# A hybrid encoder layer: the first head pair's keys and queries projected in the middle of the gates, two pairs' weights in one block

**Profiler page.** One profiled execution on the slowest core, in us unless ns is written; L12 is line 12 of the kernel. 1 busy time (PEld: TensorE's weight loads), 2 busy tenths in 40 slices (PEclk: granted clock), 3 DMA queues, 4 the chain that ended last, 5 costly groups with the idle time before them and its releaser, 6 DMA issues.

```text
span 1686.1 us, 33461 instructions; the slowest of 8 cores (1661.2 to 1686.1 us)
## 1 busy us (share of the span) xinstructions
PE 1449.0 (86%) x12048; PEld 758.3 (45%) x12048; DVE 985.1 (58%) x1333; ACT 906.4 (54%) x1438; POOL 92.0 (5%) x149
## 2 busy tenths in 40 slices
PE   1589999899877878999989988878899998999888
PEld 0244434355555334443435556433444343555653
DVE  3577352277776866634137677785683411567756
ACT  3454552267677545355237668654655422676754
POOL 0100131000000010002000000001001210000000
PEclk9999999899977998999989986899999999999889
DMA  6831824335576793173523468669334343354457
GB/s 164 144 109 48 146 76 99 79 68 122 131 165 194 253 193 115 38 145 81 122 41 78 114 137 220 190 248 201 113 96 88 81 106 78 76 119 96 112 164 262
DMA packets 213088, 215.37 MB, mean 128 GB/s; under 512 B 100288, under 2 KB 186304, under 8 KB 212160
## 3 DMA queue, kind: packets, MB, share of 16 engines
q1 hardware_dynamic: 174144, 173.61, 35.6%
q0 software_dynamic: 37488, 34.91, 14.4%
q10 hardware_dynamic: 1296, 4.72, 0.8%
HBM read 188.22 MB, written 44.04 MB: 138 GB/s over the span
## 4 chain that ended last, share of the span: by engine, by line
PE 63%; DVE 13%; DMA 7%; issue 7%; ACT 6%; SPq 3%; POOL 1%; DVEq 0%; ACTq 0%; POOLq 0%
PE psall L660 29%; PE psall L680 6%; PE psall L734 6%; PE psall L695 6%; DMA s_AR<-xw 3%; PE psall L719 3%; PE psall L654 2%; DMA y<-s_AR 2%; PE psall L875 2%; PE psall L841 2%; SPq L452 2%; DVE s_CH L1378 1%; DMA s_AR<-s_AR 1%; DVE s_AR L1431 1%; PE psall L852 1%
## 5 line engine op out<-in xcount | busy, mean ns | idle before, releaser
L660 PE MATMUL psall<-s_hT,s_wblk 128*128 128x512 bf16 (+1 forms) x2320 | 520.8, 374 | 12.1 <-DVE s_CH L1336 12.1
L1168 ACT ACTIVATE s_AR<-psall 128x1024 bf16<-128x1024 f32 (+1 forms) x288 | 273.1, 952 | 134.7 <-PE psall L778 59.9
L660 PEld LDWEIGHTS psall<-s_hT,s_wblk 128*128 128x128 bf16 x2320 | 206.0, 99 | 247.5 <-issue 26.8
L1394 DVE TENSOR_TENSOR s_AR<-s_AR,s_cb 128x1024 bf16<-128x1024 bf16 (+1 forms) x288 | 182.3, 643 | 90.6 <-ACT s_AR L1168 88.6
L1200 DVE SCALAR_TENSOR_TENSOR s_AR<-s_AR,s_small 128x1024 bf16<-128x1024 f32 x80 | 100.9, 1282 | 108.8 <-ACT s_small L1031 63.0
L734 PE MATMUL psall<-s_wblk,s_hT 128*128 128x512 bf16 x640 | 152.6, 387 | 0.0
L654 PE MATMUL psall<-s_cb,s_AR 128*128 128x128 bf16 x640 | 58.6, 252 | 94.1 <-DVE s_AR L1200 67.3
L1277 DVE CAST s_AR<-psall 128x512 bf16<-128x512 f32 x48 | 33.1, 690 | 149.1 <-PE psall L660 148.2
L1063 ACT ACTIVATE s_AR<-psall 128x512 bf16<-128x512 f32 x80 | 47.1, 595 | 118.6 <-PE psall L734 116.4
L680 PE MATMUL psall<-s_wblk,s_catA 128*128 128x512 bf16 x384 | 102.0, 389 | 9.7 <-DVE s_AR L1431 9.7
L680 PE MATMUL psall<-s_wblk,s_CH 128*128 128x512 bf16 x384 | 101.2, 387 | 0.0
(11 more groups left out here) (113 smaller groups left out, 2179.3 us busy)
## 6 DMA issues: line engine op xcount, KB each, us to landing
s_AR<-xw SPq DMA_DIRECT2D x119, 512.0 KB, 4.8
y<-s_AR SPq DMA_DIRECT2D x48, 512.0 KB, 3.7
s_AR<-vscr SPq DMA_DIRECT2D x60, 384.0 KB, 5.1
vscr<-s_AR SPq DMA_DIRECT2D x96, 192.0 KB, 2.2
s_AR<-vscr SPq DMA_DIRECT2D x24, 480.0 KB, 7.1
s_AR<-s_AR SPq DMA_DIRECT2D x192, 32.5 KB, 1.9
s_catA<-wpw POOLq DMA_DIRECT2D x12, 512.0 KB, 10.7
s_wblk<-wkq POOLq DMA_DIRECT2D x12, 512.0 KB, 6.6
```

What stands on the lines that cost most here:

```text
L660: ins = e.matmul(ps, lhsT=w[:, kc, c0:c0 + 128], rhs=cols(kc), start=(kc == 0), stop=(kc == 7))
L1168: e.activation(out=P[N % 3][:, 0:2 * w].rearrange("p (h n) -> p h n", h=2), in_=PSALL[:, b0:b0 + 1024].rearrange("p (h n) -> p h n", h=2)[ ...
L1394: e.tensor_tensor(out=pt, in0=pt, in1=mask.unsqueeze(1).to_broadcast([128, n, w]), op=ALU.mult).then_inc(sem["dve_mask"], 1)
```

**Starting point.**

- time, median of 3 runs: 1682.24 us (1681.28 to 1685.36)
- the profiled execution: its time / span of its slowest core (core 6): 1687.71 us / 1686.1 us
- spans of the 8 cores: 1661.2 to 1686.1 us
- TensorE busy, granted clock (core 6): 1449.0 us (86%), 0.941
- VectorE / ScalarE busy: 985.1 us / 906.4 us
- first job: dense stage begins / first load of pair weights issued: 280.21 us / 280.77 us
- first job: ScalarE's SiLU of one gate (L1152): 0.60 us, one each 1.73 us

**Reference program.**

```python
def encoder_layer(x, norm_pre, w_in, conv_w, conv_b, conv_ln_g, conv_ln_b, w_pw, b_pw, w_out, norm_post):
    h = rms_norm(x, norm_pre)
    z = h @ w_in                                  # 1024 -> 3584
    q, k, v, g_attn, c_a, c_b, g_conv = jnp.split(z, [int(c) for c in cuts[:6]], axis=-1)
    q = rope_partial(q.reshape(B, S, N_HEADS, HEAD_DIM))      # 8 heads of 64, the first 16 of each rotated
    k = rope_partial(k.reshape(B, S, N_HEADS, HEAD_DIM))
    v = v.reshape(B, S, N_HEADS, HEAD_DIM)
    # windows (128, dilation 1), (512, 4), (2048, 16)
    attn = dilated_mixture_attention(q, k, v).reshape(B, S, D_ATTN) * jax.nn.silu(g_attn)
    conv = conformer_conv(c_a, c_b, conv_w, conv_b, conv_ln_g, conv_ln_b, w_pw, b_pw) * jax.nn.silu(g_conv)
    y = jnp.concatenate([attn, conv], axis=-1) @ w_out
    return x + rms_norm(y, norm_post)
```

**Change tried.** The dense stage becomes one list: gates 0 to 7, all key and query chunks of the first pair, gates 8 to 15, in PSUM banks 4 to 7 by turns. The second pair's weights lie beside the first pair's in block 0 (columns 256 to 511) and are loaded with them; the third and fourth pair's lie side by side in block 1, loaded in one go after the gates and step 5 of the first pair.

```diff
+def weight_place(w):
+    return {1: (1, 0), 2: (0, 0), 4: (0, 0), 5: (1, 0), 6: (0, 0), 7: (0, 256), 8: (1, 0), 9: (1, 256), 10: (0, 0), 11: (1, 0)}[w]
+def weight_signal(w):
+    return {7: "ld_w2", 9: "ld_w3"}.get(w, "ld_w%d" % weight_place(w)[0])
+def dense_items(job):
+    gates = [("g", n) for n in range(16)]
+    return gates[0:8] + [("kq", c) for c in range(len(kq_chunks(job)))] + gates[8:16]
...
                 e.wait_ge(sem["pe_v"], m.at("pe_v", (job, len(v_tiles(job)) - 1)))
                 load_w(job, 6)
+                load_w(job, 7)
                 e.wait_ge(sem["pe_proj"], m.at("pe_proj", ("g", job, 15)))
-                load_w(job, 7)
-                e.wait_ge(sem["pe_proj"], m.at("pe_proj", ("kq", job, 0, len(kq_chunks(job)) - 1)))
                 e.wait_ge(sem["pe_pv"], m.at("pe_pv", (job, 0, 5, 1)))
                 load_w(job, 8)
-                for hp in range(3):
-                    e.wait_ge(sem["pe_proj"], m.at("pe_proj", ("kq", job, hp + 1, len(kq_chunks(job)) - 1)))
-                    e.wait_ge(sem["pe_pv"], m.at("pe_pv", (job, hp + 1, 5, 1)))
-                    load_w(job, 9 + hp)
+                load_w(job, 9)
+                for hp in (1, 3):
+                    e.wait_ge(sem["pe_proj"], m.at("pe_proj", ("kq", job, hp, len(kq_chunks(job)) - 1)))
+                    e.wait_ge(sem["pe_pv"], m.at("pe_pv", (job, hp, 5, 1)))
+                    load_w(job, 10 + hp // 2)
...
-                project_gates(job)
-                nkq = len(kq_chunks(job))
-                for c in range(nkq):
-                    if c < 4:
-                        e.wait_ge(sem["act_proj"], m.at("act_proj", ("g", job, 12 + c)))
+                items = dense_items(job)
+                for i, (kind, n) in enumerate(items):
+                    if i >= 4:
+                        item_copied(job, i - 4)
                     else:
-                        kq_copied(e, job, 0, c - 4)
-                    project_kq(job, 0, c, 4 + c % 4, 0, 8)
+                        e.wait_ge(sem["dve_c2"], m.at("dve_c2", ("cat", job, 3, i)))
+                    if kind == "g":
+                        project_gate(job, n, 4 + i % 4)
+                    else:
+                        project_kq(job, 0, n, 4 + i % 4, 0, 8)
                 e.wait_ge(sem["act_v"], m.at("act_v", (job, nv - 1)))
-                for c in range(nkq - 4, nkq):
-                    kq_copied(e, job, 0, c)
+                for i in range(len(items) - 4, len(items)):
+                    item_copied(job, i)
                 for N in range(4 * NSTEP + 2):
```

More of the change, by code:

```diff
@@ L299, in emit @@
         for name in (
-            "ld_c", "ld_cb", "ld_wg", "ld_wx", "ld_w0", "ld_w1", "ld_p0", "ld_p1", "ld_p2", "ld_p3", "ld_x0", "ld_x1", "ld_x2", "ld_pos", "ld_val", "ld_gpre", "ld_gpost",
+            "ld_c", "ld_cb", "ld_wg", "ld_wx", "ld_w0", "ld_w1", "ld_w2", "ld_w3", "ld_p0", "ld_p1", "ld_p2", "ld_p3", "ld_x0", "ld_x1", "ld_x2", "ld_pos", "ld_val", "ld_gpre", "ld_gpost",
             "ld_f0", "ld_f1", "ld_f2", "ld_r0", "ld_r1", "ld_r2", "ld_r3", "st_y0", "st_y1",
@@ L573, in load_w @@
                 else:
-                    e.dma_start(out=wblk[w % 2][:, :, 0:W], in_=src).then_inc(sem["ld_w%d" % (w % 2)], 16)
-                    m.put("ld_w%d" % (w % 2), (job, w), 16)
+                    b, c0 = weight_place(w)
+                    e.dma_start(out=wblk[b][:, :, c0:c0 + W], in_=src).then_inc(sem[weight_signal(w)], 16)
+                    m.put(weight_signal(w), (job, w), 16)
             def blank_rows(job):
@@ L737, in project_values, with project_gate, item_copied @@
                 m.put("pe_v", (job, n))
[L739 to L748, removed]
+            def project_gate(job, n, bank):
+                hp, r = divmod(n, 4)
+                if n == 0:
+                    e.wait_ge(sem["ld_w1"], m.at("ld_w1", (job, 5)))
+                project(PB[bank], wblk[1], 128 * hp, lambda kc: hT[:, kc, r, Q0:Q0 + QL]).then_inc(sem["pe_proj"], 1)
+                m.put("pe_proj", ("g", job, n))
+            def item_copied(job, i):
+                kind, n = dense_items(job)[i]
+                if kind == "g":
+                    e.wait_ge(sem["act_proj"], m.at("act_proj", ("g", job, n)))
+                else:
+                    kq_copied(e, job, 0, n)
             def project_kq(job, hp, c, bank, k0, k1):
                 kind, r, nr, m0, nm, _ = kq_chunks(job)[c]
-                slot = hp % 2
                 if kind == "q":
@@ L757, in cols @@
                     return hT[:, kc, r, m0:m0 + nm] if nr == 1 else hT[:, kc, r:r + nr, m0:m0 + nm]
+                b, c0 = weight_place(6 + hp)
                 if c == 0 and k0 == 0:
-                    e.wait_ge(sem["ld_w%d" % slot], m.at("ld_w%d" % slot, (job, 6 + hp)))
-                ins = project(ps, wblk[slot], 0 if kind == "k" else 128, cols, k0, k1)
+                    e.wait_ge(sem[weight_signal(6 + hp)], m.at(weight_signal(6 + hp), (job, 6 + hp)))
+                ins = project(ps, wblk[b], c0 if kind == "k" else c0 + 128, cols, k0, k1)
                 if k1 == 8:
@@ L969, in tensor_program @@
                         pointwise(job, go, s)
-                project_gates(job)
-                nkq = len(kq_chunks(job))
-                for c in range(nkq):
-                    if c < 4:
-                        e.wait_ge(sem["act_proj"], m.at("act_proj", ("g", job, 12 + c)))
-                    else:
-                        kq_copied(e, job, 0, c - 4)
-                    project_kq(job, 0, c, 4 + c % 4, 0, 8)
+                items = dense_items(job)
+                for i, (kind, n) in enumerate(items):
+                    if i >= 4:
+                        item_copied(job, i - 4)
+                    else:
+                        e.wait_ge(sem["dve_c2"], m.at("dve_c2", ("cat", job, 3, i)))
+                    if kind == "g":
+                        project_gate(job, n, 4 + i % 4)
+                    else:
+                        project_kq(job, 0, n, 4 + i % 4, 0, 8)
                 e.wait_ge(sem["act_v"], m.at("act_v", (job, nv - 1)))
-                for c in range(nkq - 4, nkq):
-                    kq_copied(e, job, 0, c)
+                for i in range(len(items) - 4, len(items)):
+                    item_copied(job, i)
                 for N in range(4 * NSTEP + 2):
@@ L1149, in scalar_program @@
                     evict_values(job, n)
[L1150 to L1157, removed]
+                for i, (kind, n) in enumerate(dense_items(job)):
+                    if kind == "g":
+                        e.wait_ge(sem["pe_proj"], m.at("pe_proj", ("g", job, n)))
+                        e.activation(out=catA[:, n // 4, n % 4, :].rearrange("p (a n) -> p a n", a=4),
+                                     in_=PB[4 + i % 4].rearrange("p (n a) -> p a n", a=4), func=AF.Silu).then_inc(sem["act_proj"], 1)
+                        m.put("act_proj", ("g", job, n))
+                    elif kq_chunks(job)[n][0] == "k":
+                        evict_keys(job, 0, n, 4 + i % 4)
                 for N in range(4 * NSTEP):
@@ L1379, in vector_program @@
                                                     in1=cat, op0=ALU.add, op1=ALU.mult), "cat", go, r)
-                for c, chunk in enumerate(kq_chunks(job)):
-                    if chunk[0] == "q":
-                        evict_queries(job, 0, c, 4 + c % 4)
+                for i, (kind, n) in enumerate(dense_items(job)):
+                    if kind == "kq" and kq_chunks(job)[n][0] == "q":
+                        evict_queries(job, 0, n, 4 + i % 4)
                 for bt in range(2):
```

**Outcome.** New time over old: 0.9867, so faster.

| | before | after |
|---|---|---|
| median of 4 runs | 1683.8 us | 1663.6 us |
| ratio after / before (95% interval) | | 0.9867 (0.9831 to 0.9902) |
| profiled execution: time / span of its slowest core | 1687.71 / 1686.1 us | 1666.66 / 1665.1 us (core 7) |
| mean span of the 8 cores (of the profiled executions) | 1672.8 us | 1648.9 us |

By the ratio the change takes 22 us off (17 to 28). The four runs after reach from 1654.74 to 1690.12 us; the last is one in which one die was slower at a lower clock, and it is not in the ratio. Run again on another chip, the changed kernel stood at 1659.84 against 1689.18 us, a ratio of 0.9828 (0.9792 to 0.9864): 29 us less. Both intervals hold 26 us.

A forecast was written before the change was run, and what follows sets the result against it. Each job's turn to attention was held by the rope chain, TensorE empty 8.22 us. Gains of 7.3 us plus about 1.5 us from the clock make 8.8 a job, 26 in all: 1682 to 1656 us, range 1650 to 1667.

The forecast's parts named there:

- The hole and its cause: Turn from dense projections to attention: TensorE's 8.2 us wait for the rope chain shrinks to 0.9, gaining 7.3 us a job.
- The clock: Start of attention: two slow blocks of four products run at full clock, gaining about 1.5 us more a job.
- The weights' arrival: First pair's weights, wanted after 13.8 us of gates instead of 27.7, leave some 4 us; cost 0 to 1 us a job.
- the strongest danger: Middle of the gates: loads delay each other, TensorE stands still some 9 us a job, its clock falls; ends at 1690 us.
- The later weight loads only come earlier: Weight loads after the first pair's: they are only issued earlier; no cost was put on this.

**Why the prediction was right, and which step missed.**

**The hole and its cause: right.** Forecast: of 8.2 us a job, in which TensorE waited for the first batch's rotation and scatter behind the last query copy, 7.3 are won, and a wait of 0.9 us for the last gate's SiLU stays. Measured: 8.21, 8.26 and 8.20 us went to 0.94 in each of the three jobs, on every core. This is the main cause of the result, 21.9 us. It is shown, not only argued: with the new order taken back and the new weight places kept, the wait was 8.2 us again and the kernel took 1690.9 us, against 1691.3 for the kernel before on the same chip.

**The clock: right in kind, a little small.** Forecast: 1.5 us a job more, as TensorE comes to the attention at full clock. The first six steps gained 2.2, 1.9 and 1.9 us. When the kernel before was given 36 more products, whose results nobody reads, to run in the hole, the granted clock there stayed at 1.00 instead of 0.71 and these steps took the changed kernel's 9.1 us, though the first score came as late as ever; the first four fill products took 1.04 us instead of 1.89. How much of this reached the kernel's time is open: the kernel before with the hole filled took 0.19% less, in an interval from 0.40% less to 0.02% more, and its attention in all three jobs, from the first exponential to the last, was no shorter (564.6 us against 563.3). The Trainium skill, "TensorE: Matmul & The Clock Gate", section on the HAM clock gate, has two levels, 1.2 and 2.4 GHz, chosen by how busy the array has lately been. The traces agree: the same four products took 1.89 us after 8.2 us of idleness and 1.04 us where 36 products had run in its place.

**The weights' arrival: right.** I put 0 to 1 us a job on the first pair's weights, wanted after 13.8 us of gates instead of 27.7, and named as the strongest danger that they come too late. It was 0: the load landed 6.7 to 9.0 us after its issue, and the dense stage of the first two jobs took 44.9 us before and after. With keys and queries ahead of all gates TensorE waited 9.4 us for these weights, its granted clock fell to 0.71 in that window, and the kernel was 0.33% slower than before; so the danger was real and eight gates are room enough.

**"The later weight loads only come earlier": this step failed.** I took earlier for harmless. The first half of the output weights, 1 MB, moved from the third pair's steps into the second's, where half as much had been loaded, and there it runs into the gather of rope rows: 7.7 us to land instead of 2.5, VectorE stopped for 4.1 us, TensorE for 3.2 us behind it. Steps 36 to 42 grew by 2.2 us in the first job and 1.1 in the second. The Trainium skill, "DMA: Bandwidth & Descriptors", section "Issuing engines are not separate DMA queues", says that transfers issued from different engines run on the same 16 DMA engines and interleave; here a load from the GpSimd queue held up one from the sync queue. Steps 66 to 72, which the load had left, won part of it back (1.8 and 1.0 us). With this one load put back where it was before, and all else of the change kept, the kernel took 1655.2 us against 1659.8 for the changed kernel on the same chip, every one of its times below all of the other's. So this term, which I had put at nothing, cost about 4.6 us.

**What I had not named: the block layout is half of the change.** The forecast treated the second pair's weights as one more load on the queue. With the new order and the old alternating blocks the kernel took 1683.3 us, only 0.6% less than the kernel before on the same chip: the load of the second pair's weights waited for the last gate, and TensorE waited for it at the first fill, 6.9 us in the first job and 16.5 in the three. Without room for both pairs in one block the hole moves by one group of products, and 16.5 of the 21.9 us won stay in it.

**The sum.** Forecast 26 us off, at 1656 us. Measured 22 us off (17 to 28) at 1663.6 us, and 29 (23 to 35) on a second chip. The mean of the eight cores' spans fell by 23.9 us. Of these 21.9 are the wait before the first score; 4.2 are the attention from its first exponential to its last, where the first steps gained 6.0 by the clock and the later ones gave 1.8 back; the rest of the span took 2.1 us more, which is less than it differs by from core to core, so no cause is given. That the forecast's 26 comes so near the traces is in part luck: its clock term was 1.5 us too small (4.5 against 6.0), and the load that it had put at nothing cost 4.6 us the other way.

**What to carry to other kernels.**

When an engine waits at a turn for a chain on other engines and queues, look for work that does not need the chain and already exists ahead of it, and put the chain's inputs before that work: nothing is added, and the wait is covered. Then ask the same of what the moved work needs, at both ends: here the weights for it bounded how early it could come (9 us of load under 13.8 us of gates), and the weights for the work behind it had to stop depending on the block that the covering work still holds. A load that only comes earlier is not free either: look at which small transfers run where it lands, and whose queue order hangs on them.

**What the runs showed of the hardware.**

An idle TensorE costs beyond the idleness: after 8.2 us without work the first six attention steps took about 2 us more, and 36 products with no use, run in the hole, removed that to the last tenth in all three jobs. The kernel's time fell by 0.19% with it, and no change at all lies within the interval. And a gather of four 48 KB pieces, 2.5 us to land without a 1 MB load beside it, took 7.7 us beside one from another queue that itself took 20.2 us; here the small transfer that sits on the path paid for the large one that nobody waited for yet.
